# Sample-state outer products on VectorE, eight state buffers, earlier w_out loads, later constant waits and row-wise gate maxima in a hybrid decoder layer

## The edit

It makes these edits together.

- The sample outer products leave TensorE. ScalarE multiplies a loaded state by its decay in place (`sample_decay`), and VectorE adds value times key column in two passes of 128x256 (`sample_state`). The value rows go to DRAM once a head and come back broadcast to 128 partitions, two tokens a load (`VB`). GpSimd's masked keys (`mask_key`), TensorE's `sample_outer` and, for retention heads, the transposes ahead of them are gone.
- Eight buffers hold sample states instead of four (the last 16 states use four).
- The gate maxima are found in rows: one transpose to 32x128, seven shifted maxima, one transpose back, instead of eight rounds of four matmuls, an add and a reduction.
- Half of w_out is loaded during the own stage as rooms come free, and the late order takes its third and fourth quarters a few steps later. The sample value tile comes first among the value tiles.
- The prefix input is loaded in eight pieces of 128 tokens (contiguous in each partition) instead of four of 256; the engines wait for most constants only where they use them, and SyncE holds most of its first loads back until the first piece has landed.
- The last feed-forward round takes the sample tile first, and the final gain and bias are regrouped.

```diff
-V_ORDER = (0, 1, 8, 2, 3, 4, 5, 6, 7)
+V_ORDER = (8, 0, 1, 2, 3, 4, 5, 6, 7)
-GATE_OWN = (1, 4, 7, 8, 9, 10, 11, 12, 13, 14, 16, 20)
-GATE_PRE = (0, 2, 4, 5, 6, 7, 8, 9, 10, 11, 12)
+GATE_OWN = (1, 4, 7, 11, 14, 19)
+GATE_PRE = (0, 2, 4, 6, 8)
...
-    "o00, o01, -, o10, o11, o02, o12, o20, o21, o03, o13, o22, o23, o30 t00, o31 t01, o32 t02, o33 t03, "
+    "o00, o01, -, o10, o11, -, o20, o21, o02, o12, o30, o31, o22, o03, o13, o23, o32 t00, o33 t01, "
...
-    XTP = R.at(mix0, [128, 16, 1024], BF16)
+    XTP = [R.at(mix0 + 4096 * i, [128, 16, 128], BF16) for i in range(8)]
...
-    KMB = [R.new([16, 256], BF16) for _ in range(4)]
+    VB = [R.new([128, 2, 256], BF16) for _ in range(2)]
+    KC = R.new([128, 2, 16], F32)
+    SST += [R.at(rot0 + 8192 + 2048 * i, [128, 2, 256], F32) for i in range(4)]
...
     def tensor_program(e):
-        pe.wait_ge(const_in, 16 * 7)
-        pe.wait_ge(constp_in, 16 * 2)
...
-                for h in range(4):
-                    ins = e.matmul(MB[:, h * 128:(h + 1) * 128], AA[:, k - 2, h:h + 1].to_broadcast([128, 128]), IDF, start=True, stop=True)
+                e.transpose(MB[0:32, 0:128], AA[:].rearrange("p c h -> p (c h)"), IDF).then_inc(m_full, 1)
...
-        def sample_outer(a, b):
-            u = 3 * (8 * a + b // 2) + b % 2
-            pe.wait_ge(s_free, u)
...
-            for j in range(2):
-                ins = e.matmul(SB[:, j * 256:(j + 1) * 256], KMB[b % 4][:, j * 128:(j + 1) * 128], VX8[a % 2][:, 0:256], start=True, stop=True)
-            ins.then_inc(s_full, 1)
...
         def sample_state(a, b):
-            flat = SST[n % 4][:].rearrange("p j v -> p (j v)")
-            scal = G[a] if a < 4 else IWB[:, b, a - 4:a - 3]
-            e.scalar_tensor_tensor(flat, flat, scal, SB[:, 0:512], ALU.mult, ALU.add).then_inc(s_free, 1)
+            v.wait_ge(kc_dve, a + 1)
+            v.wait_ge(vb_in[b // 2 % 2], 16 * (n // 4 + 1))
+            v.wait_ge(ssc_act, n + 1)
+            for j in range(2):
+                st = SST[sst_of(n)[0]][:, j, :]
+                ins = e.scalar_tensor_tensor(st, VB[b // 2 % 2][:, b % 2, :], KC[:, j, b:b + 1], st, ALU.mult, ALU.add)
+                if j == 0:
+                    v.step(ins)
+            ins.then_inc(ss_dve, 1)
...
+        def sample_decay(a, b):
+            a_.wait_ge(sst_in[sst_of(n)[0]], 16 * (sst_of(n)[1] + 1))
+            e.mul(SST[sst_of(n)[0]][:], SST[sst_of(n)[0]][:], G[a] if a < 4 else IWB[:, 0, b, a - 4:a - 3]).then_inc(ssc_act, 1)
...
-        e.dma_start(out=XTP[:, :, 0:256], in_=xT_pre[0]).then_inc(xp_in[0], 16)
+        for q in range(8):
+            e.dma_start(out=XTP[q][:], in_=xT_pre[q]).then_inc(xp_in[q], 16)
...
-            if hh == 7 and i >= 20 and i % 2 == 0:
-                load_wo(*divmod((i - 20) // 2, 4))
+            if (hh, i) in ((5, 6), (5, 16)):
+                load_wo(1, i // 16)
+            if (hh, i) in ((7, 30), (7, 32)):
+                load_wo(1, i // 2 - 13)
+            if hh == 7 and i in (10, 13, 19, 22):
+                load_wo(0, (10, 13, 19, 22).index(i))
...
-            e.tensor_scalar(KMB[b % 4][:], KSD[:], IDF[0:16, b:b + 1], None, ALU.mult).then_inc(kmb_pool, 1)
...
+        def store_v(a):
+            e.dma_start(out=v_smp[a], in_=VX8[a % 2][:, 0:256]).then_inc(vs_out, 16)
+        def load_v(n):
+            src = bass.AP(v_smp.tensor, n * 256, [[0, 128], [1, 512]])
+            e.dma_start(out=VB[n // 2 % 2][:].rearrange("p z w -> p (z w)"), in_=src).then_inc(vb_in[n // 2 % 2], 16)
```

More of the change, by code:

```diff
@@ L84, with sst_of @@
 THIRD = ((0, 11), (11, 22), (22, 32))
+def sst_of(n):
+    if n < 112:
+        return n % 8, n // 8, n - 8
+    return n % 4, 14 + (n - 112) // 4, n - (8 if n < 116 else 4)
 def slots(t):
@@ L141, in _tables @@
     for st in range(2):
-        for k in range(11 + st):
+        for k in range(5 + st):
             M_USE["gate", st, k] = u; u += 1
@@ L147, in _tables @@
             c, k = divmod(j - 2, 4)
-            if j == 0:
+            if j == 0 and a >= 4:
                 T_USE["prep", a, 0] = w; w += 1
@@ L244, in build_program @@
     SINIT = [R.at(si0 + 2080 * z, [128, 2, 260], F32) for z in (0, 1, 2, 3, 5, 6, 7, 4)]
-    TMPA = R.at(si0 + 8 * 2080, [128, 4, 128], F32)
+    RMX = [R.at(si0 + 8 * 2080 + 768 * i, [32, 192], F32) for i in range(2)]
+    R.off = si0 + 8 * 2080 + 2048
     sbf0 = R.off
@@ L289, in build_program @@
     QM = R.new([128, 2, 16, 16], BF16)
-    KMB = [R.new([16, 256], BF16) for _ in range(4)]
+    VB = [R.new([128, 2, 256], BF16) for _ in range(2)]
+    KC = R.new([128, 2, 16], F32)
     KSD = R.new([16, 256], F32)
-    TQ = R.new([16, 256], F32)
+    TQ = KSD
     NSM = R.new([16, 256], F32)
@@ L322, in build_program @@
     const_in = sem("const_in"); constp_in = sem("constp_in"); wg_in = sem("wg_in")
-    xp_in = [sem("xp_in%d" % i) for i in range(4)]
+    xp_in = [sem("xp_in%d" % i) for i in range(8)]; small_in = sem("small_in")
     xo_in = [sem("xo_in%d" % i) for i in range(5)]
-    csp_in = sem("csp_in"); cso_in = sem("cso_in")
+    csp_in = [sem("csp_in%d" % i) for i in range(4)]; cso_in = sem("cso_in")
     wr_in = [sem("wr_in%d" % i) for i in range(4)]
@@ L352, in build_program @@
     sig_act = sem("sig_act"); x1s_dve = sem("x1s_dve"); pg_pool = sem("pg_pool")
-    ht_dve = sem("ht_dve"); y_out = [sem("y_out%d" % i) for i in range(9)]
+    ht_dve = sem("ht_dve"); y_out = sem("y_out")
     def np_of(tt):
@@ L381, in gates @@
             if k == 0:
+                pe.wait_ge(const_in, 16 * 6)
+                pe.wait_ge(constp_in, 16 * 2)
                 pe.wait_ge(wg_in, 16)
-                x = XT if st else XTP
-                for z in range(5 if st else 4):
+                for z in range(5 if st else 8):
                     pe.wait_ge((xo_in if st else xp_in)[z], 16)
@@ L388, in gates @@
                     for dt in range(16):
-                        ins = e.matmul(MB[0:np_, tt * 8:(tt + 1) * 8], x[:, dt, tt * 128:tt * 128 + np_], WG[:, dt, :], start=(dt == 0), stop=(dt == 15))
+                        ins = e.matmul(MB[0:np_, tt * 8:(tt + 1) * 8], XT[:, dt, tt * 128:tt * 128 + np_] if st else XTP[tt][:, dt, :], WG[:, dt, :], start=(dt == 0), stop=(dt == 15))
                 ins.then_inc(m_full, 1)
@@ L431, in tensor_program @@
             for dt in range(16):
-                ins = e.matmul(DB[g % 3][:, :], XTP[:, dt, tt * 128:(tt + 1) * 128], WR[:, s:s + 2, dt, :], start=(dt == 0), stop=(dt == 15))
+                ins = e.matmul(DB[g % 3][:, :], XTP[tt][:, dt, :], WR[:, s:s + 2, dt, :], start=(dt == 0), stop=(dt == 15))
                 if dt == 7 and n - 8 in GATE_PRE:
@@ L449, in dense @@
                     for q in range(4):
-                        ins = e.matmul(DB[g % 3][:, q * 128:(q + 1) * 128], IW[:, 4 * z + q, hh - 4:hh - 3].to_broadcast([128, 128]), IDF, start=True, stop=True)
+                        ins = e.transpose(DB[g % 3][:, q * 128:(q + 1) * 128], IW[:, 4 * z + q, hh - 4:hh - 3].to_broadcast([128, 128]), IDF)
                     ins.then_inc(d_full, 1)
@@ L520, in attend @@
             ret = a < 4
-            if i == 0:
+            if i == 0 and not ret:
                 pe.wait_ge(t_free, T_USE["prep", a, 0])
@@ L546, in attend @@
                     pe.wait_ge(m_free, M_USE["bc", a, c])
-                    e.matmul(MB[:, 0:128], NEGMM[:, c, a - 4:a - 3].to_broadcast([128, 128]), IDF, start=True, stop=True).then_inc(m_full, 1)
-                sample_outer(a, 2 * c)
+                    e.transpose(MB[:, 0:128], NEGMM[:, c, a - 4:a - 3].to_broadcast([128, 128]), IDF).then_inc(m_full, 1)
                 if c > 0:
@@ L689, in vector_program @@
         v = Lane(e, v_self)
-        v.wait_ge(const_in, 16 * 7)
-        v.wait_ge(constp_in, 16 * 2)
+        v.wait_ge(small_in, 16)
+        for t in RMX:
+            v.step(e.memset(t[:, 0:64], -3.0e38))
         def gates(st, k):
@@ L711, in gates @@
                 e.tensor_tensor(AA[:], IG[:, 0:8, :], CSA[:, 0, :, :], ALU.add).then_inc(gate_aa, 1)
[L712 to L716, removed]
-                v.wait_ge(m_free, u + 1)
-                e.tensor_reduce(CSA[:, 1, c, :], TMPA[:], AX.X, ALU.max).then_inc(gate_max, 1)
-            elif k == 10:
+            elif k == 2:
+                e.tensor_copy(RMX[0][:, 64:192], MB[0:32, 0:128]).then_inc(m_free, 1)
+                v.wait_ge(m_free, u + 1)
+                for z in range(7):
+                    a, b = RMX[z % 2], RMX[(z + 1) % 2]
+                    ins = e.tensor_tensor(b[:, 64:192], a[:, 64:192], a[:, 64 - (1 << z):192 - (1 << z)], ALU.max)
+                    if z < 6:
+                        v.step(ins)
+                        v.settle()
+                ins.then_inc(gate_rm, 1)
+            elif k == 3:
+                e.tensor_copy(CSA[:, 1, :, :].rearrange("p c h -> p (c h)"), MB[:, 0:32]).then_inc(m_free, 1)
+            elif k == 4:
                 e.tensor_copy(LSTC[:].rearrange("p a c h -> p (a c h)"), MB[:, 0:64]).then_inc(m_free, 1)
```

(126 more changed lines are left out.)

140 lines of the change are left out of this document (66 added, 74 removed), and 2 rows, old and new, of the table LATE.

## The program it belongs to

```python
proj = einsum('btd,de->bte', x, w_in)                # 4 retention heads, 4 mLSTM heads, 8 gate columns
# retention, chunks of 128 tokens:
S = S * state_decay + einsum('bhsd,bhsv->bhdv', kc * k_decay, vc)
# mLSTM:
b = cumsum(fc); dlog = where(causal, b[t] - b[s] + ic[s], -inf)
mt = maximum(b + m, max(dlog, axis=-1))              # running maxima of the gates
C = sd * C + einsum('bhs,bhsd,bhsv->bhdv', sw, kc, vc)
# sample tokens: one step with a state (256 x 256 per head and token) that is read and returned
S = g * S + k^T v;   C = e^{lf+m-m'} * C + e^{ig-m'} * k v^T
mix = concatenate([ret_o, m_o]) @ w_out
x1 = layer_norm(alpha * x + mix)
x2 = layer_norm(alpha * x1 + square(relu(x1 @ w_ff1)) @ w_ff2 + (p @ w_pe) * sigmoid(x1 @ w_pe_gate))
```

## Where the time went without the edit

| | before |
|---|---|
| median of 3 runs (lowest to highest) | 2296.65 us (2286.63 to 2296.98) |
| profiled execution: its own time, its span (slowest core) | 2282.49 us, 2280.9 us |
| spans of the 8 cores | 2264.4 to 2280.9 us |
| TensorE matmul busy | 2105.4 us (92%) |
| VectorE, ScalarE, GpSimd busy | 887.3, 537.0, 543.6 us |
| 500 to 700 us: PE, DVE, ACT, POOL busy of 200 us | 190.8, 92.0, 83.4, 88.8 us |
| 700 to 900 us: PE, DVE, ACT, POOL busy of 200 us | 192.0, 99.3, 119.3, 70.8 us |
| 500 to 900 us: DMA share of 16 engines | 0.68, 0.69 |
| 900 to 1060 us: PE busy of 160 us, granted clock | 127.9 us, 0.89 |

### Its profile

One profiled execution on the slowest core, in us unless ns is written; L12 is line 12 of the kernel. 1 busy time (PEld: TensorE's weight loads), 2 busy tenths in 40 slices (PEclk: granted clock), 3 DMA queues, 4 the chain that ended last, 5 costly groups with the idle time before them and its releaser, 6 DMA issues.

```text
span 2280.9 us, 37811 instructions; the slowest of 8 cores (2264.4 to 2280.9 us)
## 1 busy us (share of the span) xinstructions
PE 2105.4 (92%) x13470; PEld 1198.2 (53%) x13470; DVE 887.3 (39%) x1725; ACT 537.0 (24%) x1148; POOL 543.6 (24%) x772
## 2 busy tenths in 40 slices
PE   3889999999999999779699998999999999999994
PEld 1444464554565555434368874555555555555541
DVE  1341034454445454336452265232323232323268
ACT  0001103333355556424352110101010101010111
POOL 2221013454433333322123452000000000000024
PEclk9999999999999999979899999999999999999997
DMA  9557434776675686793454555444444444444402
GB/s 166 84 89 129 73 61 95 172 155 153 157 181 149 137 177 151 129 231 77 73 101 80 94 84 102 79 72 77 72 78 73 76 73 76 73 75 74 75 38 113
DMA packets 122151, 240.75 MB, mean 106 GB/s; under 512 B 12146, under 2 KB 96626, under 8 KB 107890
## 3 DMA queue, kind: packets, MB, share of 16 engines
q0 software_dynamic: 43888, 144.40, 39.9%
q1 hardware_dynamic: 78082, 93.94, 14.3%
HBM read 338.45 MB, written 44.24 MB: 168 GB/s over the span
## 4 chain that ended last, share of the span: by engine, by line
PE 82%; DMA 7%; DVE 6%; issue 3%; POOL 1%; ACT 0%; DVEq 0%; another core or an unknown queue 0%; SPq 0%; POOLq 0%; ACTq 0%
PE d L670 20%; PE d L681 18%; PE d L432 9%; PE d L463 9%; PE d L478 9%; PE d L635 6%; PE d L596 3%; DMA arena<-st_ret 2%; PE sb L497 1%; DMA arena<-c_id 1%; DMA C_s<-arena 1%; DMA arena<-w_out 1%; PE xb L506 1%; DMA arena<-x_own 1%; DVE arena L1041 1%
## 5 line engine op out<-in xcount | busy, mean ns | idle before, releaser
L681 PE MATMUL d<-arena 128*128 128x512 bf16 x2048 | 447.9, 381 | 9.6 <-DVE arena L945 9.6
L670 PE MATMUL d<-arena 128*128 128x347 bf16 (+1 forms) x3072 | 454.4, 311 | 0.0
L670 PEld LDWEIGHTS d<-arena 128*128 128x128 bf16 x3072 | 300.3, 98 | 153.8 <-issue 0.2
L681 PEld LDWEIGHTS d<-arena 128*128 128x128 bf16 x2048 | 200.0, 98 | 256.2 <-issue 20.6
L432 PE MATMUL d<-arena 128*128 128x512 bf16 x1024 | 238.4, 385 | 38.4 <-DMA arena<-c_id 35.0
L1291 ACT ACTIVATE arena<-d 128x347 f32<-128x347 f32 (+1 forms) x192 | 88.4, 461 | 773.1 <-PE d L670 753.4
L1049 DVE TENSOR_TENSOR arena<-arena 128x347 bf16<-128x347 f32 (+1 forms) x192 | 137.3, 718 | 324.7 <-ACT arena L1291 324.7
L478 PE MATMUL d<-arena 128*128 128x347 bf16 (+1 forms) x1536 | 253.8, 316 | 1.6 <-ACT arena L1154 1.6
L1061 DVE TENSOR_TENSOR arena<-arena,d 128x512 f32<-128x512 f32 (+1 forms) x231 | 158.9, 688 | 240.6 <-PE d L681 235.1
L463 PE MATMUL d<-arena 128*128 128x512 bf16 x1024 | 248.0, 389 | 0.0
L478 PEld LDWEIGHTS d<-arena 128*128 128x128 bf16 x1536 | 144.2, 99 | 75.5 <-issue 2.3
(11 more groups left out here) (215 smaller groups left out, 1904.5 us busy)
## 6 DMA issues: line engine op xcount, KB each, us to landing
arena<-w_in POOLq DMA_DIRECT2D x48, 1024.0 KB, 11.4
arena<-w_ff POOLq DMA_DIRECT2D x64, 512.0 KB, 6.3
arena<-w_ff POOLq DMA_DIRECT2D x32, 1024.0 KB, 10.1
arena<-st_ret SPq DMA_DIRECT2D x64, 256.0 KB, 4.0
retS_s<-arena SPq DMA_DIRECT2D x64, 256.0 KB, 4.0
arena<-st_C SPq DMA_DIRECT2D x64, 256.0 KB, 3.6
C_s<-arena SPq DMA_DIRECT2D x64, 256.0 KB, 3.5
arena<-w_out POOLq DMA_DIRECT2D x16, 512.0 KB, 12.2
```

The source lines that it names most:

```text
L670: ins = e.matmul(DB[g % 3][:, 0:n], W1[ft % 4][:, dt, :], X1T[:, dt, t0:t0 + n], start=(dt == 0), stop=(dt == 15))
L681: ins = e.matmul(DB[g % 3][:, :], HT[:, fl, tt * 128:tt * 128 + 128], W2[cb][:, fl, :], start=(fl == 0), stop=(fl == 7))
```

## Measured

Run time went down by 0.82%.

The changed kernel takes 2275 us where the kernel before takes 2287 to 2297 us; the ratio is 0.9918 with a 95% interval of 0.9889 to 0.9946, so it is about 19 us faster, not 84.

What follows compares the result with a forecast made beforehand. TensorE was taken to bound the kernel, busy 92% of the span. Gains of 50 + 9 + 17 + 12 + 9 + 9 + 5 = 111 us, less about 27 us of new waits, left 84 us: 2212 us, range 2178 to 2252.

Steps and rivals of the forecast that it cites:

- new waits would take back a quarter of the gain: Own stage: shorter chunks, a longer chain and broadcasts on loaded DMA queues cost about 27 us, leaving 84 us.
- The way to a slower end: ScalarE, in order, waits for state loads and holds up TensorE's casts and copies: about 2325 us; slower had chance 0.06.
- The outer products, 50 us and 9 us of waits: Own stage: 256 outer products leave TensorE, saving their 49.9 us of work and 9.0 us of waits.
- 12 us of waits on the sample update: With SB shared by nobody, most of TensorE's 16.0 us of waits on the sample update go.
- The start, 9 us: First matmul no longer waits 35.0 us for a constant; some 12 us sooner, counted as 9 for busy queues.
- Early w_out, 9 us: With half of w_out loaded early, most of TensorE's 10.9 us of waits for it go.
- The tail, 5 us: End of the kernel: the regrouped tail was put at a gain of 5 us.
- The gates, 17 us: TensorE's gate matmuls, 18.1 us, go; the few transposes replacing them leave 17 us of gain.

Runs made afterwards that it cites:

- the older store: Against the changed kernel, a state load is issued two samples later, so SyncE waits for a store issued three samples ago instead of one; 2252 us, ratio 0.9858.

## Looking back

### Why the prediction was wrong

The forecast was 2212 us, in a range of 2178 to 2252 us; measured were 2275 us, faster by 19 us and not by 84.

**The main cause.** The move of the samples' outer products from TensorE to VectorE, counted as the largest gain, was a loss. VectorE needs the value rows on all partitions; they are broadcast from DRAM by SyncE's queue, asked for only three samples ahead and behind waits for stores to land, and they come late: VectorE waited 97.3 us for them, TensorE 57.6 us for the cast behind VectorE's update, and more for ScalarE's other work behind that cast. With a constant in place of the broadcast the kernel took 2190 us, 78 us less by the ratios to the kernel before and 85 us less by the times; with the broadcasts kept, but issued ahead of the state loads, into four buffers, and past fewer waits for stores, 2207 us. With the outer products put back on TensorE and all other parts kept it took 2216 us, 52 to 60 us less than the change.

**The step that failed** is the sentence that new waits would take back a quarter of the gain, about 27 us. The new waits took back 78 to 85 us. The prediction priced the new work by engines' busy time (ScalarE's 79 us, VectorE's passes) and found room for it. The busy times were about right: ScalarE's passes took 86.2 us and VectorE's 121.8 us (before 91.6), in idle time, and without the broadcast that chain hardly held up TensorE, whose wait for the cast was then 2.9 us. What was not priced is a transfer with a deadline: when it is issued, by which queue, behind what, and how long it takes to land. The diff had it all: two buffers, a load three samples ahead, and a state load with a wait for the last store one line above it. Of the DMA queues I named only their load, 0.68; the added bytes (240.75 to 249.13 MB) were not the main cost, for the kernel of 2207 us moves them too. The way to a slower end that the prediction named, ScalarE holding up TensorE while it waits for state loads, had the path right and the cause wrong: ScalarE waited 34.6 us for state loads, and what reached TensorE came from VectorE's wait for the values. Its price of 2325 us does not add up either: one to two us lost in each of 64 chunks beyond what is saved would be some 2360 to 2425 us.

The Trainium skill, page "DMA: Bandwidth & Descriptors", section "Anatomy of one DMA — SWDGE (gpsimd) path", says that a DMA engine never waits on a semaphore: the wait is done by the issuing sequencer before it dispatches. The trace agrees for SyncE's queue: between the store at 646.66 us and the load at 651.61 us nothing was issued. The same page of the Trainium skill, section "Rules for kernel authors", advises to issue a DMA early and to wait on its semaphore late. Four buffers let the values be asked for earlier, and the older store is waited for later after its issue; the runs agree, with 24 to 29 us for the first alone, 14 to 23 us for the second, and 61 to 68 us for both together with the values' load put ahead of the state load.

**The terms of the sum.**

- The outer products, 50 us and 9 us of waits, and 12 us of waits on the sample update: the own stage should have lost all that, 71 us, and it lasted 672.8 us instead of 670.6. Even without any broadcast the move is worth only 34 us of the own stage (598.2 against 632.1 us with the outer products kept on TensorE), and 25 us of the whole (2191 against 2216 us). Two terms were too large. TensorE's busy time in the stage fell by 35 us (606.1 to 570.8), not by 50: the 256 matmuls of 274 ns would fill 70 us end to end and cover 49.9, so their records overlap one another, and they may overlap their neighbours' as well. And the waits on SB were not the move's to win: with the outer products still on TensorE, but eight state buffers (which were not tried alone), the 16.0 us for the sample update were 3.1 us, and all of TensorE's idle time in the stage was 26 us, no more than the 28 us without any broadcast.
- A second loss came with the waits. TensorE's granted clock, a mean over the two levels of 2.4 and 1.2 GHz, was 0.95 and 0.92 in the windows from 500 and 700 us of the changed kernel, where TensorE stood idle for 23 and 38 of 200 us, and 1.00 in both with the outer products on TensorE, where it was idle for 7 and 8 us. Of the 75 us by which the own stage is longer than without the broadcast, 59 us are idle time, and 16 us are the same matmuls taking longer, at a granted clock of 0.95 and not 0.99 in the stage's mean.
- The start, 9 us: right. The first matmul began 10 us sooner (24.8 against 35.0 us), the next head's weights held it up by 10.8 instead of 3.4 us, as feared, and the prefix ended 8.4 us sooner.
- Early w_out, 9 us: right as a wait, but given back. The 10.9 us of waits for w_out are gone in the changed kernel, but the last head's attention lagged behind, so that the late stage was 5.5 us longer. With the outer products on TensorE it was 10.6 us shorter (345.0 to 334.4), with 5.5 us of waits for w_out left; what made the rest was not taken apart.
- The tail, 5 us: 12 us (29.3 to 17.3), so more than twice the forecast.
- The gates, 17 us: not tried alone. The prefix, with its first half of them, ran as long from its first to its last matmul as before (269.4 and 271.2 us) with 7.4 us more of waiting for weights in it, so it gave some 6 us there.

The parts other than the move were thus worth about 70 us where the prediction had some 40 for them (and 12 more in the waits on the sample update that it gave to the move), and the move cost 52 to 60 us where the prediction had a gain of 71 less 27.

### What to carry to other kernels

Work that moves to an idle engine brings its operands along: before counting busy time, write down for each new transfer when it is issued, what stands ahead of it in the issuing engine's program, and when it is needed. In a queue that runs in order, a wait for a store to land belongs behind everything that does not depend on it, and a transfer that takes 6 us, behind stops of 5 us, needs more lead than it seems: three samples, about 16 us (an estimate from 672.8 us for 128 samples), were too short for 30 of 64 broadcasts. A change of many parts is best timed with its largest part undone: here that showed a gain of 70 us behind one of 19 us.

### What the runs showed of the hardware

The broadcast of 1 KB to 128 partitions, 128 KB in all, landed in 6.3 us (median, from 3.1 to 21.2), no sooner than a state load of 256 KB on the same queue (4.8 and 5.2 us), while the 16 DMA engines were busy for 0.75 and 0.77 of the windows from 500 and 700 us: half the bytes did not land sooner. VectorE's pass over 128x256 in SBUF took 0.517 us as a mean, against 0.715 us for one of 128x512 that reads PSUM in the kernel before, so that 128 states cost 121.8 us in two half passes each where they had cost some 92 us in one.

An fp32 matmul with the identity showed in the trace as two instructions, and the transpose that replaced it as one: 64 of 275 ns became 32 of 273 ns for the rows of the inter-chunk weights, as these lines of the kernel before (L450) and of the changed one show:

```profile
L450 PE MATMUL d<-arena x64: 275/275/328, 632.1 to 883.7; 128*128 128x128 f32 x64
```

```profile
L464 PE MATMUL d<-arena x32: 272/273/275, 624.1 to 883.3; 128*128 128x128 f32 x32
```
